# Attention masks multiplied in on GpSimd after the exponential, in place of a bias matmul on TensorE

## The chip, the cores and the metric

The kernel runs on the eight cores of one Trainium2 chip. Each core works alone on its share: one half of a prompt sequence (1,024 tokens, with the 128 tokens before it) and 16 of the 128 short sample sequences (8 new tokens each). No core waits for another. The metric is the device time in microseconds of the slowest core for one launch.

Each core has five engines with their own instruction queues: TensorE (PE, matrix products; loading its weights is shown as PEld), VectorE (DVE), ScalarE (ACT, activation functions), GpSimd (POOL) and SyncE (SP, which here only starts transfers). An engine executes its queue in program order, and waits on semaphores that other engines or transfers raise.

## The reference, cut to what matters

One layer of a decoder. The part around the change is sliding-window attention with a learned sink per head: 16 query heads, 4 key/value heads (4 query heads share one), 64 values per head, window 128, in blocks of 128 rows.

```
diff = qpos[:, :, None] - kpos[:, None, :]
mask = (diff >= 0) & (diff < WINDOW) & (kpos[:, None, :] >= 0)
s = einsum('bnqkgd,bnskd->bnkgqs', qb, kk) * (HEAD_DIM ** -0.5)
s = where(mask, s, MASK_VALUE)
m = maximum(max(s), sink)
e = exp(s - m)
p = e / (sum(e) + exp(sink - m))
o = einsum('bnkgqs,bnskd->bnqkgd', p, vv)
```

The kernel leaves out the maximum, which cancels: it forms exp(s), sums it, adds exp(sink) and divides. A masked position has to contribute nothing to the sum nor to the output. That can be had by adding a very negative number before the exponential, or by multiplying the exponential by 0.

Before the attention stand a normalization, one projection that gives queries, keys, values and the inputs of a convolution branch, and that branch; behind it the output projection, a squared-relu MLP of width 8,192 and a last normalization.

## The kernel before, in words

The program is written as a list of operations in one order. A helper (`Sched.add`) notes for each which tiles it reads and writes, and from that makes the semaphore waits; each engine gets its operations in the order in which they are written. Nothing is reordered. `S.barrier()` makes the next operation of every engine wait for all earlier work of all engines, transfers among them.

The stages on each core are: normalization, input projection for the convolution branch and the convolution; the query, key and value projections with the layer norm of the convolution between them; a barrier; attention; a barrier; output projection; the MLP in four slices of up and down projection; last normalization.

The attention stage first sets things up. GpSimd sets a scratch tile `rscr`, and issues three transfers, which also convert from float32 to bfloat16: `KcT`, the cached keys, and twice `Vcd`, the cached values (lines 792 to 795 of the kernel before, issued through the helper on line 265). VectorE builds five tiles `MB` of 128x512 (line 788): 0 where the mask allows, -30000 where not.

Then it goes through 36 items, 9 query blocks (the ninth is the samples) by 4 key/value heads. `attn_A` of an item computes scores and exponentials, `attn_B` the output and the division. The order is written as A(0), A(1), B(0), A(2), B(1), and so on: B of an item stands behind A of the next. Everything is double buffered by the item's parity `k`: score banks `sP` and `sC`, output banks `bO` and `bD` (together all 8 PSUM banks), the exponentials `PT` and the denominator `den`.

- A, on TensorE: for the current key block a matmul of `ident` by `MB` puts the bias into `sC` (line 813), and the score matmul adds to it (814). The same for the previous key block into `sP` (818, 819). For a sample item the second is the bias (824) and 16 small matmuls of 32 columns (826).
- A, on ScalarE: two exponentials from PSUM into `PT` (830, 832).
- B, on TensorE: values by `PT` into `bO` (841, 842; in sample items 847 and 16 small ones on 849), then `ones` by `PT` into `bD`, which sums over the keys (856, 857).
- B, on VectorE and ScalarE: `den` is `bD` plus the sink (888, VectorE); its reciprocal is formed on ScalarE as exp(-ln(x)) (890 and 891); VectorE multiplies `bO` by it into `AT`, in two halves (894).

So TensorE's queue reads A(i+1), B(i), A(i+2), B(i+1); ScalarE's reads exponentials of i+1, logarithm and exponential of `den` of i, exponentials of i+2; VectorE's reads `den`, `AT`, `AT` of one item after the other. GpSimd has nothing to do in the stage after its three transfers; its next operation is the load of a weight tile once the first quarter of the output projection is done.

Of the kernel before, what the change touches and what calls it, by code (L numbers as in the profile page):

```python
# [9 lines left out]
ALU = mybir.AluOpType  # L10

D = 2048
NCORES = 8
RECIP_MODE = "act"
NT_DVE = 11


# [166 lines left out]
def build_nc():  # L184
    nc = bass.Bass("TRN2", target_bir_lowering=False)
    S = Sched()
# [33 lines left out]
    with es:  # L220
# [23 lines left out]
        ident = alloc("ident", [128, 128], BF16)  # L244
        identf = alloc("identf", [128, 128], F32)
        ones = alloc("ones", [128, 128], BF16)
        masks = alloc("masks", [128, 5, 128], BF16)
# [86 lines left out]
        def norm_tr(blk, tb):  # L334
            k = blk % 3
            xb = xnb[k]
            for g in range(4):
# [20 lines left out]
              reads=["identf"], writes=["identf"])  # L358
# [7 lines left out]
              writes=["esink"])  # L366
# [432 lines left out]
        def attn_A(qbk, kvh):  # L799
            k = acnt[0] % 2  # L800
# [8 lines left out]
            mC = 3 if smp else 0  # L809
            mP = 4 if smp else (2 if qbk == 1 else 1)  # L810

            def qk_c(e):
                e.matmul(sC[:], ident[:], MB[mC][:], start=True, stop=False)
                return e.matmul(sC[:], KT[h0:h0 + 64, jp, qbk * 128:(qbk + 1) * 128], qrhs, start=False, stop=True)
            S.add("pe", qk_c, reads=qkeys + [("KT", qbk), ("MB", mC), "ident"], writes=[("pb", 2 + k)])
            if not smp:
                def qk_p(e):
                    e.matmul(sP[:], ident[:], MB[mP][:], start=True, stop=False)
                    return e.matmul(sP[:], KT[h0:h0 + 64, jp, (qbk - 1) * 128:qbk * 128], qrhs, start=False,
                                    stop=True)  # L820
                S.add("pe", qk_p, reads=qkeys + [("KT", qbk - 1), ("MB", mP), "ident"], writes=[("pb", k)])
            else:
                def qk_p(e):
                    ins = e.matmul(sP[:], ident[:], MB[mP][:], start=True, stop=False)
                    for s_ in range(16):
                        ins = e.matmul(sP[:, s_ * 32:(s_ + 1) * 32], KcT[h0:h0 + 64, s_, jp, :],
                                       QT[h0:h0 + 64, jp, 8, s_ * 32:(s_ + 1) * 32], start=False, stop=(s_ == 15))
                    return ins
                S.add("pe", qk_p, reads=qkeys + ["KcT", ("MB", mP), "ident"], writes=[("pb", k)])
            S.add("act", lambda e: e.activation(out=ptC[:], in_=sC[:], func=AF.Exp, scale=0.125),  # L830
                  reads=[("pb", 2 + k)], writes=[("PT", k, 1)])
            S.add("act", lambda e: e.activation(out=ptP[:], in_=sP[:], func=AF.Exp, scale=0.125),
                  reads=[("pb", k)], writes=[("PT", k, 0)])
            return (qbk, kvh, k, tq, bO, bD, ptP, ptC)

        def attn_B(ctx):
# [282 lines left out]
```

How the kernel before makes its waits and increments, by code:

```python
        def run(ename, eng, final=False):  # L129
            seen = {}
            for op in self.ops[ename]:
                need = {}
                for d in op.deps:
                    if d.dma:
                        s, v = d.dsem, d.dval
                    else:
                        s, v = csem[d.eng], d.semval
                    if need.get(id(s), (None, 0))[1] < v:
                        need[id(s)] = (s, v)
                if op.prewait is not None:
                    s, v = op.prewait
                    if need.get(id(s), (None, 0))[1] < v:
                        need[id(s)] = (s, v)
                for k, (s, v) in need.items():
                    if seen.get(k, 0) < v:
                        eng.wait_ge(s, v)
                        seen[k] = v
                ins = op.fn(eng)
                if op.dma:
                    ins.then_inc(op.dsem, 16)
                elif op.sig:
                    ins.then_inc(csem[ename], 1)
            if final:
                for k, (s, v) in finals.items():
                    if seen.get(k, 0) < v:
                        eng.wait_ge(s, v)
```

The softmax here doesn't subtract the row's maximum and nothing guards it: scores larger than these inputs give would overflow.

## Time and profile before

| what | value |
|---|---|
| time, median of 2 runs (lowest to highest) | 1941.23 us (1830.34 to 2052.11) |
| profiled execution, its own time | 1828.25 us |
| its span on the slowest core, core 3 | 1826.4 us |
| spans of the eight cores | 1812.9 to 1826.4 us |
| PE busy, share of the span, instructions | 1592.6 us, 87%, 8516 |
| DVE busy | 601.0 us, 33%, 1003 |
| ACT busy | 348.5 us, 19%, 614 |
| POOL busy | 66.2 us, 4%, 67 |
| attention stage in it | about 493 to 616 us |

The two runs shown lie 12% apart. The profiled execution agrees with the lower one. The span is counted from the first to the last instruction of one core; the execution's own time is 1.8 us longer.

A busy share is an average over stages that are bound by different things. The attention stage is 123 us of 1826 us, and in it no engine is busy all the time: the chain through it is made of short pieces on several engines. Times in rows are microseconds from the span's start. The busy time of a matmul record includes its latency, so that records of neighbouring matmuls overlap; the distance between starts tells how fast they follow each other. PEclk is the clock that TensorE was granted, 1.00 for 2.4 GHz and 0.50 for 1.2 GHz.

### The profile page before, as it was taken

The numbers are of one execution on the slowest core, as the hardware profiler recorded it, in microseconds if no ns is written. First come the engines' busy times: TensorE is split into PE (matmuls) and PEld (weight loads), VectorE is DVE, ScalarE is ACT, GpSimd is POOL, SyncE is SP. The second block draws the span as 40 slices with busy tenths as digits, with TensorE's granted clock in tenths as the row PEclk, the third lists the DMA queues.
The fourth block names the chain that finished last, engine by engine and source line by source line (L and its number), as shares of the span: only waits on it lengthen the run. The fifth ranks groups of instructions, "written<-read, shape, count | busy, mean of one in ns | idle before, by whom it ended". The sixth has DMA issues, their size and how long they took to land.

```text
span 1826.4 us, 21438 instructions; the slowest of 8 cores (1812.9 to 1826.4 us)
## 1 busy us (share of the span) xinstructions
PE 1592.6 (87%) x8516; PEld 810.8 (44%) x8516; DVE 601.0 (33%) x1003; ACT 348.5 (19%) x614; POOL 66.2 (4%) x67
## 2 busy tenths in 40 slices
PE   1589996488576798779999999999999999999994
PEld 1245553144222343346644466544566444665441
DVE  2449888144344222422122122111122211221124
ACT  3410000255367301421100011100011000111003
POOL 1000000000100000000000000000000000000000
PEclk9789998699799899889999999999999999999997
DMA  9604534633470456045435363525454343635234
GB/s 229 132 1 53 52 53 68 111 58 47 66 50 1 145 132 91 2 70 70 70 59 80 49 90 47 93 47 81 58 73 67 61 78 51 88 47 92 46 70 184
DMA packets 121107, 135.23 MB, mean 74 GB/s; under 512 B 18480, under 2 KB 116656, under 8 KB 116816
## 3 DMA queue, kind: packets, MB, share of 16 engines
q0 software_dynamic: 114864, 94.47, 37.3%
q1 hardware_dynamic: 6144, 39.37, 7.0%
q8 instruction: 69, 1.13, 0.3%
q14 instruction: 30, 0.25, 0.0%
HBM read 217.69 MB, written 15.99 MB: 128 GB/s over the span
## 4 chain that ended last, share of the span: by engine, by line
PE 75%; ACT 7%; issue 7%; DVE 6%; DMA 4%; SPq 0%; DVEq 0%; ACTq 0%
PE pb L960 27%; PE pb L990 26%; PE pb L406 7%; PE pb L928 6%; PE pb L486 3%; PE pb L680 3%; DMA ncs<-st_raw 2%; DVE den L888 1%; ACT den L890 1%; ACT den L891 1%; PE pb L344 1%; ACT xnb L1004 1%; DVE AT L894 1%; DMA W<-w_out 1%; ACT xnb L324 1%
## 5 line engine op out<-in xcount | busy, mean ns | idle before, releaser
L990 PE MATMUL pb<-W,AT 128*128 128x512 bf16 x2304 | 502.1, 381 | 12.9 <-DVE h L995 7.1
L960 PE MATMUL pb<-xT,W 128*128 128x384 bf16 x3072 | 501.7, 327 | 0.9 <-ACT xT L349 0.9
L960 PEld LDWEIGHTS pb<-xT,W 128*128 128x128 bf16 x3072 | 301.1, 98 | 201.1 <-issue 3.0
L990 PEld LDWEIGHTS pb<-W,AT 128*128 128x128 bf16 x2304 | 225.6, 98 | 289.0 <-issue 21.5
L968 ACT ACTIVATE rtmp<-pb 128x384 f32<-128x384 f32 x192 | 87.2, 489 | 793.8 <-PE pb L960 769.9
L971 DVE TENSOR_TENSOR AT<-rtmp 128x384 bf16<-128x384 f32 x192 | 101.6, 557 | 408.3 <-ACT rtmp L968 408.0
L995 DVE TENSOR_TENSOR h<-h,pb 128x512 f32<-128x512 f32 x144 | 99.0, 687 | 375.8 <-PE pb L990 375.8
L406 PE MATMUL pb<-xT,W 128*128 128x384 bf16 (+1 forms) x768 | 138.5, 341 | 4.9 <-ACT xnb2a L324 3.1
L928 PE MATMUL pb<-W,AT 128*128 128x512 bf16 x576 | 133.5, 395 | 6.9 <-DVE AT L894 5.1
L680 PE MATMUL pb<-W,xT 128*128 128x512 bf16 x448 | 104.5, 388 | 30.2 <-DVE rt L646 29.5
L467 DVE SCALAR_TENSOR_TENSOR acc<-UT,convp,acc 128x1024 f32<-128x1024 bf16 (+1 forms) x160 | 118.4, 811 | 0.0
L406 PEld LDWEIGHTS pb<-xT,W 128*128 128x128 bf16 x768 | 76.7, 101 | 63.3 <-issue 12.8
L928 PEld LDWEIGHTS pb<-W,AT 128*128 128x128 bf16 x576 | 57.8, 101 | 79.9 <-issue 18.8
L680 PEld LDWEIGHTS pb<-W,xT 128*128 128x128 bf16 x448 | 43.2, 100 | 82.6 <-issue 37.6
L344 PE MATMUL pb<-ident,xnb 128*128 128x128 bf16 x208 | 24.0, 263 | 60.2 <-DVE xT L352 32.1
L486 PE MATMUL pb<-UT,diag 128*128 128x512 bf16 x320 | 73.5, 385 | 2.6 <-DVE yT L507 2.6
L933 DVE TENSOR_TENSOR h<-h,pb 128x512 f32<-128x512 f32 x36 | 24.7, 686 | 83.5 <-PE pb L928 57.2
L486 PEld LDWEIGHTS pb<-UT,diag 128*128 128x128 bf16 x320 | 31.4, 98 | 40.5 <-issue 5.3
L894 DVE TENSOR_TENSOR AT<-pb,den 64x256 bf16<-64x256 f32 x72 | 30.4, 422 | 56.7 <-ACT den L891 56.2
L344 PEld LDWEIGHTS pb<-ident,xnb 128*128 128x128 bf16 x208 | 15.9, 113 | 68.9 <-issue 67.6
L412 ACT ACTIVATE sig<-pb 128x384 f32<-128x384 f32 (+1 forms) x24 | 12.0, 500 | 167.9 <-PE pb L406 161.6
L1004 ACT ACTIVATE xnb<-h 128x2048 bf16<-128x2048 f32 x9 | 17.2, 1910 | 124.7 <-DVE h L995 124.7
(120 smaller groups left out, 782.2 us busy)
## 6 DMA issues: line engine op xcount, KB each, us to landing
W<-w_up POOLq DMA_DIRECT2D x16, 2048.0 KB, 19.1
W<-w_down POOLq DMA_DIRECT2D x16, 2048.0 KB, 15.3
xs<-xin SPq DMA_DIRECT2D x10, 1024.0 KB
h<-xin SPq DMA_DIRECT2D x9, 1024.0 KB
y<-h SPq DMA_DIRECT2D x9, 1024.0 KB
W<-w_in POOLq DMA_DIRECT2D x8, 1024.0 KB, 28.0
W<-w_out POOLq DMA_DIRECT2D x4, 2048.0 KB, 16.1
W<-w_in POOLq DMA_DIRECT2D x3, 2048.0 KB, 18.5
```

The costliest lines, as they stand in the source:

```text
L344: ins = e.transpose(pbf(bank)[:, j, :], xb[:, c * 128:(c + 1) * 128], ident[:])
L406: ins = e.matmul(bank[:, 0:n], Wt[:, kc, col:col + 128], xT[:, kc, t0:t1], start=(kc == 0), stop=(kc == 15))
L467: S.add("dve", lambda e, src=src, dst=dst, wj=wj: e.scalar_tensor_tensor(out=dst, in0=src, scalar=wj, in1=dst, op0=ALU.mult, op1=ALU.add), ...
L486: ins = e.matmul(bank[:, 0:512], dg[:, j, :], ut[:, tau0 - 30 + j:tau0 - 30 + j + 512], start=(j == NT_DVE), stop=(j == 30))
L680: ins = e.matmul(bank[:], xT[:, kc, b * 128:(b + 1) * 128], Wt[:, kc, :], start=(kc == 0), stop=(kc == 15))
L894: S.add("dve", lambda e, hs=hs: e.tensor_tensor(out=outs[hs], in0=in0s[hs], in1=in1s[hs], op=ALU.mult), reads=[("pb", 4 + k)] + [("den", k ...
L928: ins = e.matmul(bank[:], AT[:, c, (b - 1) * 128:b * 128], Wt[:, c, :], start=(c == 0), stop=(c == 15))
L960: ins = e.matmul(banks[tg][:, 0:384], Wt[:, kc, fc * 128:(fc + 1) * 128], xT[:, kc, 128 + tg * 384:128 + (tg + 1) * 384], start=(kc == 0), ...
L968: S.add("act", lambda e, r=r, bank=banks[tg]: e.activation(out=r[:], in_=bank[:, 0:384], func=AF.Relu), reads=[("pb", 3 * k + tg)], writes ...
L971: S.add("dve", lambda e, r=r, fcg=fcg, tg=tg: e.tensor_tensor(out=AT[:, fcg, tg * 384:(tg + 1) * 384], in0=r[:], in1=r[:], op=ALU.mult), r ...
L990: ins = e.matmul(bank[:], AT[:, c, (b - 1) * 128:b * 128], Wt[:, c, :], start=(c == 0), stop=(c == 15))
L995: S.add("dve", lambda e, hv=hv, bank=bank: e.tensor_tensor(out=hv, in0=hv, in1=bank[:], op=ALU.add), reads=[("pb", 6 + k), ("h", b, dg)], ...
```

## The change

The bias matmuls go: each score matmul now starts its own accumulation in the bank. In their place GpSimd multiplies each `PT` tile in place by the mask (1 or 0, bfloat16, broadcast over the four heads) after ScalarE has written the exponential. The `MB` tiles are still built, and the score matmuls still wait for them. Everything behind it is unchanged.

```diff
--- before.py
+++ after.py
@@ -12,6 +12,7 @@
 D = 2048
 NCORES = 8
 RECIP_MODE = "act"
+MASK_MODE = "pool"
 NT_DVE = 11
 
 
@@ -809,28 +810,52 @@
             mC = 3 if smp else 0
             mP = 4 if smp else (2 if qbk == 1 else 1)
 
+            pe_mask = (MASK_MODE == "pe")
+
             def qk_c(e):
-                e.matmul(sC[:], ident[:], MB[mC][:], start=True, stop=False)
-                return e.matmul(sC[:], KT[h0:h0 + 64, jp, qbk * 128:(qbk + 1) * 128], qrhs, start=False, stop=True)
+                if pe_mask:
+                    e.matmul(sC[:], ident[:], MB[mC][:], start=True, stop=False)
+                return e.matmul(sC[:], KT[h0:h0 + 64, jp, qbk * 128:(qbk + 1) * 128], qrhs, start=not pe_mask,
+                                stop=True)
             S.add("pe", qk_c, reads=qkeys + [("KT", qbk), ("MB", mC), "ident"], writes=[("pb", 2 + k)])
             if not smp:
                 def qk_p(e):
-                    e.matmul(sP[:], ident[:], MB[mP][:], start=True, stop=False)
-                    return e.matmul(sP[:], KT[h0:h0 + 64, jp, (qbk - 1) * 128:qbk * 128], qrhs, start=False,
+                    if pe_mask:
+                        e.matmul(sP[:], ident[:], MB[mP][:], start=True, stop=False)
+                    return e.matmul(sP[:], KT[h0:h0 + 64, jp, (qbk - 1) * 128:qbk * 128], qrhs, start=not pe_mask,
                                     stop=True)
                 S.add("pe", qk_p, reads=qkeys + [("KT", qbk - 1), ("MB", mP), "ident"], writes=[("pb", k)])
             else:
                 def qk_p(e):
-                    ins = e.matmul(sP[:], ident[:], MB[mP][:], start=True, stop=False)
+                    ins = None
+                    if pe_mask:
+                        ins = e.matmul(sP[:], ident[:], MB[mP][:], start=True, stop=False)
                     for s_ in range(16):
                         ins = e.matmul(sP[:, s_ * 32:(s_ + 1) * 32], KcT[h0:h0 + 64, s_, jp, :],
-                                       QT[h0:h0 + 64, jp, 8, s_ * 32:(s_ + 1) * 32], start=False, stop=(s_ == 15))
+                                       QT[h0:h0 + 64, jp, 8, s_ * 32:(s_ + 1) * 32], start=not pe_mask,
+                                       stop=(s_ == 15) or not pe_mask)
                     return ins
                 S.add("pe", qk_p, reads=qkeys + ["KcT", ("MB", mP), "ident"], writes=[("pb", k)])
             S.add("act", lambda e: e.activation(out=ptC[:], in_=sC[:], func=AF.Exp, scale=0.125),
                   reads=[("pb", 2 + k)], writes=[("PT", k, 1)])
             S.add("act", lambda e: e.activation(out=ptP[:], in_=sP[:], func=AF.Exp, scale=0.125),
                   reads=[("pb", k)], writes=[("PT", k, 0)])
+            if not pe_mask:
+                if not smp:
+                    vC = ptC[:].rearrange("p (i t) -> p i t", i=4)
+                    vP = ptP[:].rearrange("p (i t) -> p i t", i=4)
+                    mCv = masks[:, mC, :].unsqueeze(1).to_broadcast([128, 4, 128])
+                    mPv = masks[:, mP, :].unsqueeze(1).to_broadcast([128, 4, 128])
+                else:
+                    vC = ptC[:].rearrange("p (s i t) -> p s i t", i=4, t=8)
+                    vP = ptP[:].rearrange("p (a t) -> p a t", t=8)
+                    mCv = masks[:, 3, :].rearrange("p (s t) -> p s t", t=8).unsqueeze(2).to_broadcast(
+                        [128, 16, 4, 8])
+                    mPv = masks[:, 4, 0:8].unsqueeze(1).to_broadcast([128, 64, 8])
+                S.add("pool", lambda e: e.tensor_tensor(out=vC, in0=vC, in1=mCv, op=ALU.mult),
+                      reads=[("PT", k, 1), "masks"], writes=[("PT", k, 1)])
+                S.add("pool", lambda e: e.tensor_tensor(out=vP, in0=vP, in1=mPv, op=ALU.mult),
+                      reads=[("PT", k, 0), "masks"], writes=[("PT", k, 0)])
             return (qbk, kvh, k, tq, bO, bD, ptP, ptC)
 
         def attn_B(ctx):
```

In the changed kernel the diff's lines stand lower: the score matmuls are on 818 and 825, the two multiplications on 855 and 857, the matmuls of B on 866, 867, 881 and 882.

TensorE's queue in the steady part of the attention stage, in the kernel before. `MB` are the bias tiles, `PT_1` the exponentials of the current block and `PT_0` those of the previous one:

```order
L841 MATMUL pb<-PT_1_95,Vd 128x512
L842 MATMUL pb<-PT_0_94,Vd 128x512
L856 MATMUL pb<-PT_1_95,ones 128x512
L857 MATMUL pb<-PT_0_94,ones 128x512
L813 MATMUL pb<-MB_99,ident 128x512
L814 MATMUL pb<-QT,KT 128x512
L818 MATMUL pb<-MB_100,ident 128x512
L819 MATMUL pb<-QT,KT 128x512
L841 MATMUL pb<-PT_1_93,Vd 128x512
```

The same place in the changed kernel, with the semaphores that an instruction waits for:

```order
L866 MATMUL pb<-PT_1_95,Vd 128x512 [waits cs_pool]
L867 MATMUL pb<-PT_0_94,Vd 128x512
L881 MATMUL pb<-PT_1_95,ones 128x512
L882 MATMUL pb<-PT_0_94,ones 128x512
L818 MATMUL pb<-QT,KT 128x512 [waits cs_act]
L825 MATMUL pb<-QT,KT 128x512 [waits cs_act]
L866 MATMUL pb<-PT_1_93,Vd 128x512 [waits cs_pool,cs_dve]
```

Eight matmuls per item became six, and the first matmul of B waits for GpSimd (`cs_pool`) where it waited for ScalarE.

GpSimd's queue at the start of the attention stage in the changed kernel, again with the waits:

```order
L776 MEMSET rscr 128x512 [waits cs_pe,cs_act,cs_dve,ds_pool5,ds_pool4,ds_sp7,ds_sp6,ds_sp5,ds_sp4,ds_sp3,ds_sp2,ds_sp1,ds_sp0,ds_sp11,ds_sp10,ds_sp9,ds_sp8]
L266 DMA KcT<-ckT 128x4096
L266 DMA Vcd<-cvK 128x64x64 x2
L855 TENSOR_TENSOR PT_1_93<-PT_1_93,masks 128x512 [waits cs_act]
L857 TENSOR_TENSOR PT_0_92<-PT_0_92,masks 128x512 [waits cs_act]
L855 TENSOR_TENSOR PT_1_95<-PT_1_95,masks 128x512 [waits cs_act]
L857 TENSOR_TENSOR PT_0_94<-PT_0_94,masks 128x512 [waits cs_act]
```

The 72 multiplications of the 36 items stand behind the transfers `KcT` and `Vcd`, two for each item; before, nothing stood there but the next weight load.

## Rows read from the trace of the kernel before

**Rows 1.** Chain that ended last, near 550 us: start, us, what

```profile
549.68 0.70 DVE den L888
...
550.47 0.64 ACT den L890
...
551.19 0.64 ACT den L891
```

**Rows 2.** Groups, 494 to 617 us: count, busy us, mean ns, idle before

```profile
L888 DVE TENSOR_TENSOR den<-pb,esink 128x512 f32<-128x512 f32 x36 | 24.9, 692 | 9.2 <-PE pb L857 8.1
...
L813 PE MATMUL pb<-MB,ident 128*128 128x512 bf16 x36 | 14.5, 404 | 14.4 <-DVE MB L788 14.4
...
L818 PE MATMUL pb<-MB,ident 128*128 128x512 bf16 x32 | 13.1, 410 | 0.0
...
L824 PE MATMUL pb<-MB,ident 128*128 128x512 bf16 x4 | 1.6, 390 | 0.0
```

**Rows 3.** Timeline of one item in the steady part: start, us, engine, line, instruction

```profile
524.67 0.69 DVE L888 TENSOR_TENSOR den<-pb,esink 128x512 f32<-128x512 f32 x1
...
525.45 0.63 ACT L890 ACTIVATE den<-den 128x512 f32<-128x512 f32 x1 [0.80 <-DVE den L888]
...
526.17 0.63 ACT L891 ACTIVATE den<-den 128x512 f32<-128x512 f32 x1
...
526.71 0.58 ACT L830 ACTIVATE PT<-pb 128x512 bf16<-128x512 f32 x1
...
526.91 0.86 DVE L894 TENSOR_TENSOR AT<-pb,den 64x256 bf16<-64x256 f32 x2 [1.55 <-ACT den L891]
...
527.19 0.59 ACT L832 ACTIVATE PT<-pb 128x512 bf16<-128x512 f32 x1
527.79 0.69 DVE L888 TENSOR_TENSOR den<-pb,esink 128x512 f32<-128x512 f32 x1
...
528.03 0.38 PE L841 MATMUL pb<-PT,Vd 128*128 128x512 bf16 x1 [0.93 <-ACT PT L832]
...
528.67 0.38 PE L857 MATMUL pb<-PT,ones 128*128 128x512 bf16 x1
```

**Rows 4.** Timeline of the stage's first B, and the last `den`

```profile
499.79 0.59 PE L841 MATMUL pb<-PT,Vd 128*128 128x512 bf16 x1 [0.19 <-ACT PT L832]
...
501.02 0.63 PE L857 MATMUL pb<-PT,ones 128*128 128x512 bf16 x1
...
501.76 0.69 DVE L888 TENSOR_TENSOR den<-pb,esink 128x512 f32<-128x512 f32 x1 [7.31 <-PE pb L857]
...
612.50 0.69 DVE L888 TENSOR_TENSOR den<-pb,esink 128x512 f32<-128x512 f32 x1
```

**Rows 5.** GpSimd's timeline at the start of the attention stage

```profile
494.16 2.76 POOL L265 DMA_DIRECT2D Vcd<-cvK  x1 [0.20 <-issue]
...
511.76 2.74 POOL L265 DMA_DIRECT2D Vcd<-cvK  x1 [14.84 <-issue]
```

**Rows 6.** Groups of GpSimd by shape, whole span: count, busy us, mean ns, idle

```profile
L775 POOL MEMSET rscr<- 128x512 f32 x1 | 0.5, 524 | 15.8 <-DMA W<-w_out 15.8
L356 POOL TENSOR_SCALAR_AFFINE_SELECT identf<-identf 128x128 f32<-128x128 f32 x1 | 0.3, 287 | 0.2 <-POOL identf L355 0.2
...
L185 POOL MEMSET const-float32-0.0<- 128x1 f32 x1 | 0.1, 98 | 0.5 <-issue 0.5
```

**Rows 7.** Stretches: bounds, us, busy us (count) by engine, PEclk, DMA share, GB/s

```profile
98.00:102.00 4.00, 2.64 (x14) 1.32 (x13) 0.42 (x1) 1.19 (x2) 0.00 (x0) 0.50 0.01 4
500.00:504.00 4.00, 4.00 (x9) 0.90 (x8) 0.69 (x2) 1.99 (x5) 0.00 (x0) 0.50 0.93 105
504.00:508.00 4.00, 4.00 (x14) 1.18 (x12) 1.67 (x4) 2.37 (x5) 0.00 (x0) 0.79 2.41 154
608.00:612.00 4.00, 1.21 (x19) 0.63 (x19) 1.93 (x4) 2.61 (x5) 0.00 (x0) 0.94 0.00 0
```

## The prediction

> **What bounds the kernel now.** The chain that ended last was read first, then the groups and the timeline of the stage that the change touches, then GpSimd's own timeline. The page's table of engines says that TensorE is busy 87% of the span, which would make removed matmuls a gain. In the attention stage it is not so: there the chain runs den, logarithm, exponential, `AT`, den, on VectorE and ScalarE [rows 1], and no matmul is on it in the steady part. The reader should follow one item [rows 3]. Its den starts at 524.67, the next at 527.79: 3.12 us per item. Between them stand den 0.69, ln 0.63, exp 0.63 and two halves of `AT`, 0.86, with about 0.1 us from one engine to another (525.45 after 525.36, 526.91 after 526.80). Over the stage den goes from 501.76 to 612.50, 35 steps in 110.74 us [rows 4], 3.16 each; the excess over 3.12 lies in the first few items. TensorE idles 0.93 us before each B for ScalarE's exponential [rows 3], so it has room already.
>
> What is slack, and what has none, comes from the same rows. Call the start of den(i) T. ScalarE's two exponentials of item i+2 start at T+2.04 and T+2.52 and end at T+2.62 and T+3.11; B(i+2) starts at T+3.36 (528.03); its fourth matmul starts 0.64 later and takes 0.38; den can follow 0.11 after a last matmul (501.76 after 501.02+0.63) [rows 3, 4]. So den(i+2) could start at T+4.49, but VectorE takes it at T+6.24. The slack is 1.75 us per item, and whatever is put between exponential and B uses it up first.
>
> **What the change removes.** 36+32+4 bias matmuls [rows 2]. Neighbours follow each other in 0.21 us (528.03 to 528.67 in three steps, [rows 3]), so that is 72 x 0.21 = 15 us of TensorE's time. None of it is on the chain: taken at 0, below that bounded by the two bias matmuls of item 0, ahead of the first exponential, 1 us, which is hidden behind the stall that follows. Building `MB` stays.
>
> **What it adds, first: a stall at the stage's start.** The multiplications stand in GpSimd's queue behind `KcT` and both `Vcd` transfers. The first `Vcd` is issued at 494.16, the second only starts at 511.76, after 14.84 us in which GpSimd does nothing that shows, and ends at 514.50 [rows 5]. Before, nobody waited for that: `Vcd` is first read near 600 us. Now item 0's `PT` is multiplied from about 514.6. B(0) started at 499.79 and den(0) at 501.76 [rows 4].
>
> The price M of one multiplication (two inputs, one output, 512 elements, bfloat16) has no row. Bounds: one written stream of 512 elements is 0.52 us, and with 0.10 for one element it is 0.83 ns per element; one in, one out is 0.287 for 128 elements, (0.287-0.098)/127 = 1.49 ns per element, so 0.86 us for 512 [rows 6]. A second input cannot be cheaper than none: low end 0.86. Twice the one-in-one-out time is the high end, 1.62. I take one more stream on top of the nearest row: (1.49+0.83) x 512 + 98 = 1.29 us.
>
> By the Trainium skill (GPSIMD Engine Reference, Performance versus the Vector engine) a two-input elementwise operation pops about one element in 2.6 cycles, because both inputs share one read port; as an estimate from that page M would be some 1.2 us, and the forecast 3 us lower. The same page has ordinary elementwise work belong on VectorE, which speaks against this change. No run so far shows a two-input operation on GpSimd.
>
> So item 0's two multiplications end at 514.6 + 2.58 = 517.2, B(0) starts 0.25 later at 517.4. TensorE has then been idle since A(1) and has the low clock, as it had at 500 to 504 [rows 7]; with it B takes 1.97 us to den (501.76 less 499.79) [rows 4]. den(0) moves from 501.76 to 519.4: **17.6 us**.
>
> **Second: latency in each item.** The first multiplication starts at T+2.77 (0.15 after the first exponential), both end at T+2.77+2M, B follows 0.25 later, den 1.13 later at the high clock (0.64+0.38+0.11), 1.97 at the low one. So den(i+2) is at T+4.15+2M, or T+4.99+2M, and per item it is half of that: with M = 1.29, 3.37 us at the high clock and **3.79 us** at the low one, against 3.12. GpSimd itself is busy 2.58 us of them, so it isn't the bound: the latency is. At the high clock M would be hidden up to (6.24-4.15)/2 = 1.05 us, at the low one up to 0.63.
>
> **Which clock.** Before, the clock was low from the barrier on, TensorE was busy without a pause from 500 to 504, and the clock rose in 504 to 508 [rows 7]. It had eight matmuls per item for that. The changed stage starts with 12 matmuls in one piece (B(0), A(2), B(1), A(3)), about 5 us,, which may or may not raise the clock; after that six matmuls per item, 0.41 us apart at the low clock (499.79 to 501.02 in three steps, [rows 4]), 2.5 us in 3.79. A row that resembles this, 2.64 us busy in 4 at 98 to 102, is at the low clock. Should the clock rise, six matmuls at 0.21 are 1.3 us in 3.37; at 608 to 612, with 1.21 busy in 4, the clock was falling [rows 7]. The cores meet their stalls at different moments and the slowest of eight counts, so one that stays low sets the time. I take the low clock for the slowest core.
>
> **Sum** against the profiled execution (1828.25 us; the median of the two runs, 1941.23, is of one like it, 1830.34, and one 12% above, which I leave aside): 17.6 at the start. Then 35 steps of 3.79 instead of 110.74 in all: 132.7 - 110.7 = 21.9. The four sample items have 16 small matmuls in B, up to 0.35 us longer each: with half per step, 0.7. The barrier behind, the output projection and the MLP are the same work shifted; their first matmuls were at the low clock already. 1828.25 + 17.6 + 21.9 + 0.7 = **1868 us**, 2.2% slower. I give 1867, since M can also be a little lower.
>
> **Rivals.**
>
> (a) The forecast: stall, and low clock in the slowest core. With M from 1.1 to 1.6 it gives 1860 to 1880 (each 0.1 us of M is 3.5 us over 35 steps and 0.2 at the start). Chance 0.50; about 0.3 of it above 2%.
>
> (b) Stall, but the high clock holds on every core: 17.6 + 35 x 3.37 - 110.7 + 0.7 = 25.5, 1854 us; with M at 0.86 the old loop of 3.12 binds again and only the stall stays, 1844. For it: the 5 us piece of work; against it: the thin work later. Chance 0.26, nearly all within 2%.
>
> (c) GpSimd's multiplication is far slower than the rows suggest, 2 us or more (bfloat16, operands in pieces of 8 in the samples). At M = 2.0: (4.99+4.0)/2 = 4.5 us per item, 35 x 4.5 - 110.7 = 46.8, and 19 at the start: 1894. Chance 0.10.
>
> (d) VectorE and GpSimd hold each other up, and the chain's own pieces get longer: three VectorE instructions per item, each behind half a multiplication, 3 x 0.6 = 1.9 us per item, some 60 us on the stall: above 1900. Nothing in the rows speaks for it; GpSimd did nothing beside VectorE here. Chance 0.05. The Trainium skill (SBUF — State Buffer, Who interferes with whom) has a VectorE instruction with two SBUF inputs contend with one of GpSimd that reads SBUF; by that rule it would not come, since den and `AT` have one input in PSUM. No run so far shows it.
>
> (e) Not slower: the pause before the second `Vcd` doesn't hold GpSimd's queue, so that the multiplications run in it, and M is at most 1.05. Then both costs are hidden, the loop of 3.12 stays, and the time is 1828 to 1832. It decides at one point: whether the first multiplication starts near 499 or at 514.6. Against it: the queue is in order and the second `Vcd` is ahead. Chance 0.08. That the masks were not applied on GpSimd at all is excluded by the queue's order, which has the 72 instructions.
>
> A gain has no mechanism: the chain in rows 1 contains nothing that was removed. I leave it 0.01.
>
> **Range and chances.** (a) and (b) hold 0.76, from 1844 to 1880. To leave out no more than 2 in 10 the range takes in (b) to its low end and the lower half of (c): 1843 to 1892. 2% of 1828 is 36.6 us, about what a measurement of this kernel can tell from no change; the line is at 1865. Slower by over 2%: 0.31 of (a), 0.02 of (b), (c) 0.10, (d) 0.05 and some weight for M above 1.29, together 0.50. Within 2%: 0.49. Faster: 0.01.
>
> **What would show it.** First multiplication after 511.76+2.74 on the slowest core, den(0) 17 to 18 us later than the barrier's distance before; if it starts right after the exponential, the stall was wrong. Distance of den in the steady part 3.79 with the granted clock at 0.50, or 3.37 at 1.00; TensorE waiting for GpSimd before B, no longer for ScalarE. Mean of the multiplication near 1.29; at 1.05 and less with the high clock, the step on latency is wrong. The rest of the program, from the output projection on, should take as long as before; if it doesn't, something that I costed at nothing has moved.

## The result, and the profile after

| | kernel before | changed kernel |
|---|---|---|
| median of the runs (lowest to highest) | 1829.56 us (1825.53 to 2052.11, 10 runs) | 1861.43 us (1858.63 to 2131.33, 11 runs) |
| profiled execution, its own time | 1828.25 us | 1858.63 us |
| its span on the slowest core | 1826.4 us, core 3 | 1856.8 us, core 1 |
| spans of the eight cores | 1812.9 to 1826.4 us | 1845.5 to 1856.8 us |
| mean granted clock of the cores | 0.952 to 0.956 | 0.917 to 0.922 |
| PE, POOL instructions | 8516, 67 | 8444, 139 |

The ratio is 1.0188, with a 95% interval of 1.0156 to 1.0219: the changed kernel is 1.9% slower. The forecast was 1867 us, which is 37 us above the median that ten runs now give for the kernel before; measured are 32 us more. The 1941.23 us with which the prediction began was the median of two runs, one of them disturbed by a state of the chip that any kernel can meet, and such runs are left out of the ratios and of e12's time below. The forecast of 1867 stands below 1941.23, but it was worked out against the 1828.25 of the profiled execution and means a slower kernel.

Where the 32 us are can be read from two distances on every core. The first goes from the first `MB` tile, with which VectorE starts the attention stage, to the first den; the second goes over the 35 steps from the first den to the last.

| us | kernel before, 8 cores | changed, 8 cores | changed, core 1 |
|---|---|---|---|
| stage's start to den(0) | 8.66 to 8.70 | 22.9 to 25.5 | 24.5 |
| den(0) to den(35) | 110.0 to 112.2 | 125.9 to 126.5 | 126.5 |
| den(35) to the end | 1211.6 to 1214.9 | 1211.9 to 1214.0 | 1214.0 |

The first grew by 15.8 us on core 1, the second by 15.8 us against core 3 before [rows 4], and the rest of the program is the same. The slowest core of the changed kernel happened to enter the stage 1.3 us earlier, so that 15.8 + 15.8 - 1.3 = 30.3 us stand against 30.4 us in the spans.

**The start.** GpSimd's timeline, core 1 of the changed kernel (start, us, engine, line, instruction, idle time before it and who ended that):

```profile
492.85 2.76 POOL L266 DMA_DIRECT2D Vcd<-cvK  x1 [0.20 <-issue]
509.14 2.74 POOL L266 DMA_DIRECT2D Vcd<-cvK  x1 [13.53 <-issue]
511.90 1.16 POOL L855 TENSOR_TENSOR PT<-PT,masks 128x512 bf16<-128x512 bf16 x1
513.01 1.15 POOL L857 TENSOR_TENSOR PT<-PT,masks 128x512 bf16<-128x512 bf16 x1
```

and the other engines in the same stretch:

```profile
514.30 0.58 PE L866 MATMUL pb<-PT,Vd 128*128 128x512 bf16 x1 [19.20 <-POOL PT L857]
...
515.54 0.63 PE L882 MATMUL pb<-PT,ones 128*128 128x512 bf16 x1
...
516.28 0.69 DVE L913 TENSOR_TENSOR den<-pb,esink 128x512 f32<-128x512 f32 x1 [23.14 <-PE pb L882]
```

The second `Vcd` transfer waits as in [rows 5], and the first multiplication starts 0.02 us after it (509.14 + 2.74 = 511.88). TensorE has waited 19.2 us for it, VectorE 23.1 us. The multiplications follow each other in 1.11 us; their record, 1.15, includes a little overlap. B(0) then takes 1.98 us to den, which is the low clock's value in [rows 4].

**The steady part.** The chain that ended last, core 1, over two items (start, us, what):

```profile
559.78 0.70 DVE den L913
...
560.56 0.64 ACT den L915
...
561.82 0.59 ACT PT L839
...
562.54 0.40 POOL PT L855
562.93 0.71 issue
563.65 1.16 POOL PT L857
564.81 0.24 issue
565.05 0.59 PE pb L866
...
567.02 0.70 DVE den L913
```

One turn of this chain is 567.02 - 559.78 = 7.24 us and serves two items: 3.62 us each. It is another loop than in [rows 1]. den of item i holds up ScalarE's exponentials of item i+2, they hold up GpSimd, GpSimd holds up B, and B den(i+2). `AT` isn't in it. The item between, at 562.90, comes 3.12 us after its neighbour, the old distance, and the next 4.12 us after that:

```profile
562.90 0.69 DVE L913 TENSOR_TENSOR den<-pb,esink 128x512 f32<-128x512 f32 x1
...
565.05 0.59 PE L866 MATMUL pb<-PT,Vd 128*128 128x512 bf16 x1 [1.30 <-POOL PT L857]
...
567.02 0.69 DVE L913 TENSOR_TENSOR den<-pb,esink 128x512 f32<-128x512 f32 x1 [1.02 <-PE pb L882]
```

The stage as groups (count, busy us, mean ns, idle before and whom it waited for) and as stretches (busy us and count of PE, PEld, DVE, ACT, POOL; PEclk; DMA share; GB/s), core 1:

```profile
L855 POOL TENSOR_TENSOR PT<-PT,masks 128x512 bf16<-128x512 bf16 x36 | 41.1, 1142 | 48.1 <-ACT PT L839 48.1
...
L919 DVE TENSOR_TENSOR AT<-pb,den 64x256 bf16<-64x256 f32 x72 | 30.4, 422 | 56.4 <-ACT den L916 55.9
L913 DVE TENSOR_TENSOR den<-pb,esink 128x512 f32<-128x512 f32 x36 | 24.9, 692 | 41.0 <-PE pb L882 40.4
...
L866 PE MATMUL pb<-PT,Vd 128*128 128x512 bf16 x32 | 18.7, 586 | 43.7 <-POOL PT L857 43.7
```

```profile
516.00:520.00 4.00, 3.92 (x9) 0.69 (x8) 2.13 (x4) 2.23 (x4) 1.33 (x2) 0.50 2.40 154
560.00:600.00 40.00, 31.73 (x68) 6.12 (x66) 17.36 (x34) 24.63 (x45) 24.49 (x23) 0.50 0.00 1
```

The matmul records show 586 to 631 ns, those of [rows 2] 390 to 410: TensorE has the low clock, and it had it on all eight cores almost throughout (three cores had one stretch of 3 to 4 us above it, between 508 and 523 us). den is 692 ns in both kernels, and the two halves of `AT` take 0.86 us as in [rows 3].

### The profile page after: what moved, and what is told of

It is laid out like the page before. It is cut to its first block, busy times and chain, and to the rows that moved or that the text cites. A ratio compares the mean times of both kernels' runs of the same rounds, so it can differ in the third digit from the quotient of the medians.

```text
span 1856.8 us, 21573 instructions; the slowest of 8 cores (1845.5 to 1856.8 us)
## 1 busy us (share of the span) xinstructions
PE 1607.5 (87%) x8444; PEld 805.8 (43%) x8444; DVE 601.2 (32%) x1003; ACT 348.5 (19%) x614; POOL 146.8 (8%) x139
## 3 DMA queue, kind: packets, MB, share of 16 engines
q8 instruction: 68, 1.11, 0.2%
## 4 chain that ended last, share of the span: by engine, by line
PE 75%; issue 8%; ACT 6%; DVE 4%; DMA 4%; POOL 2%; SPq 0%; ACTq 0%; DVEq 0%; POOLq 0%
PE pb L985 27%; PE pb L1015 25%; PE pb L407 7%; PE pb L953 6%; PE pb L487 3%; PE pb L681 3%; DMA ncs<-st_raw 2%; POOL PT L857 1%; PE pb L345 1%; ACT xnb L1029 1%; DMA xs<-xin 1%; ACT xnb L325 1%; DMA W<-w_out 1%; DVE den L913 1%; ACT den L915 1%
## 5 line engine op out<-in xcount | busy, mean ns | idle before, releaser
L681 PE MATMUL pb<-W,xT 128*128 128x512 bf16 x448 | 104.4, 388 | 30.4 <-DVE rt L647 29.5
L266 POOL DMA_DIRECT2D W<-w_up x16 | 18.3, 1142 | 529.3 <-PE pb L985 256.7
L266 POOL DMA_DIRECT2D W<-w_down x16 | 18.3, 1141 | 486.5 <-PE pb L1015 245.9
L866 PE MATMUL pb<-PT,Vd 128*128 128x512 bf16 x32 | 18.7, 586 | 43.7 <-POOL PT L857 43.7
L919 DVE TENSOR_TENSOR AT<-pb,den 64x256 bf16<-64x256 f32 x72 | 30.4, 422 | 56.4 <-ACT den L916 55.9
## 6 DMA issues: line engine op xcount, KB each, us to landing
W<-w_down POOLq DMA_DIRECT2D x16, 2048.0 KB, 14.2
```

Of the source, the lines that this page charges most:

```text
L266: return S.add(q, lambda e: e.dma_start(out=out, in_=in_), reads=reads, writes=writes, dma=True)
L681: ins = e.matmul(bank[:], xT[:, kc, b * 128:(b + 1) * 128], Wt[:, kc, :], start=(kc == 0), stop=(kc == 15))
```

## The experiments

Each of them is the changed kernel or the kernel before with one edit; e6, e8, e11 and e12 join several. The last two columns are the two distances of the table above, over the eight cores. Ratios are against runs of the kernel before on the same chip in the same session: its median was 1829.0 us beside e1 to e4, 1829.3 us beside e5 to e8 and 1832.3 us beside e9 to e12. In this last group its times lie further apart (1826 to 1847 us), so the intervals are wide; against 1829.56 us e10 would be at 0.983.

| kernel | median us | ratio (95%) | start to den(0) | den(0) to den(35) |
|---|---|---|---|---|
| e1_first_item_only | 1843.81 | 1.0082 (1.0066 to 1.0098) | 23.0 to 25.9 | 110.7 to 112.7 |
| e2_second_load_later | 1846.11 | 1.0094 (1.0076 to 1.0112) | 10.0 to 10.1 | 126.7 to 128.0 |
| e3_matmuls_kept | 1850.59 | 1.0116 (1.0100 to 1.0132) | 22.9 to 26.2 | 113.2 to 116.5 |
| e4_no_masks | 1827.27 | 0.9986 (0.9976 to 0.9997) | 8.1 to 8.2 | 110.0 to 110.1 |
| e5_half_width | 1841.71 | 1.0077 (1.0055 to 1.0099) | 22.2 to 24.9 | 110.2 to 110.3 |
| e6_both | 1839.30 | 1.0060 (1.0040 to 1.0080) | 10.6 | 116.0 to 122.6 |
| e7_reorder_before | 1814.93 | 0.9930 (0.9912 to 0.9947) | 8.7 | 96.0 to 100.6 |
| e8_reorder_after | 1847.74 | 1.0109 (1.0093 to 1.0125) | 10.0 | 127.6 to 128.4 |
| e9_masks_on_dve | 1852.10 | 1.0103 (1.0038 to 1.0168) | 8.7 | 137.0 to 137.1 |
| e10_reorder_sum_first | 1798.02 | 0.9802 (0.9718 to 0.9886) | 7.8 | 78.0 to 83.5 |
| e11_all_moves_after | 1808.63 | 0.9866 (0.9813 to 0.9918) | 9.2 | 86.5 to 93.7 |
| e12_scalar_order | 1802.35 (two runs) | 0.9833 (0.9750 to 0.9917) | 7.8 | 85.7 to 87.5 |

**The stall alone.** The masks go through GpSimd in item 0 only, the other 35 items keep their bias matmuls.

```diff
-            pe_mask = (MASK_MODE == "pe")
+            pe_mask = not (qbk == 1 and kvh == 0)
```

> Only item 0 has its masks multiplied on GpSimd; the other 35 keep the bias matmuls. Theory S (two separate costs: a stall behind the second Vcd transfer, 14 to 17 us, and latency in each item, (4.99+2x1.11)/2 = 3.61 us against 3.12 at the low clock): the stall alone, 1829.6 + 15 to 17 = 1845 to 1847 us, den to den after that as in the kernel before, 3.12 to 3.16 us on average. Rival L (the loss is the low clock that six instead of eight matmuls leave, and GpSimd's queue costs nothing): no change, 1830. Rival Q (GpSimd's start-up, some us for its first multiplication): a change of 2 to 6 us.

Measured: 1843.81 us, 15 us more than before and 1 us below what was expected. Core 5, the slowest, GpSimd and then VectorE:

```profile
510.82 2.74 POOL L266 DMA_DIRECT2D Vcd<-cvK  x1 [14.99 <-issue]
513.57 1.16 POOL L855 TENSOR_TENSOR PT<-PT,masks 128x512 bf16<-128x512 bf16 x1
```

```profile
521.81 0.69 DVE L913 TENSOR_TENSOR den<-pb,esink 128x512 f32<-128x512 f32 x1 [0.77 <-PE pb L882]
524.94 0.69 DVE L913 TENSOR_TENSOR den<-pb,esink 128x512 f32<-128x512 f32 x1
```

Two multiplications of 72 cost half of the whole loss. den(0) is as late as in the changed kernel, and after a first step of 3.86 us (517.95 to 521.81) the old loop of 3.13 us runs.

**The wait alone taken away.** The second `Vcd` transfer stands behind the two multiplications of the 13th item; it is first read near 600 us in the kernel before.

```diff
-        for dup in range(2):
+        def vcd_load(dup):
...
+        vcd_load(0)
...
             ctx = attn_A(*it)
+            if it == (4, 0):
+                vcd_load(1)
```

> All masks on GpSimd, but the second Vcd transfer is issued after the multiplications of item 12 instead of ahead of those of item 0. Theory S: den(0) comes about 9 us after the bias tiles are built, as in the kernel before, where it was 23 to 25; den to den stays near 3.61; the 2.74 us of the later issue cost 1 to 3 us once. 1829.6 + 15 + 2 = 1845 to 1848 us. Rival L: nothing changes against the changed kernel, 1860. A third way: the later transfer waits in GpSimd's queue again, as it did before for 12 to 15 us, and the stall only moves: 1858 to 1862.

Measured: 1846.11 us, as expected. den(0) comes 10.0 us after the stage's start instead of 24.5, and the 35 steps take 1 us more than in the changed kernel. Core 3, GpSimd at the start and where the transfer now stands:

```profile
498.32 1.15 POOL L856 TENSOR_TENSOR PT<-PT,masks 128x512 bf16<-128x512 bf16 x1 [1.85 <-ACT PT L840]
...
543.90 2.80 POOL L266 DMA_DIRECT2D Vcd<-cvK  x1
546.73 1.16 POOL L856 TENSOR_TENSOR PT<-PT,masks 128x512 bf16<-128x512 bf16 x1
```

The first multiplication now waits for ScalarE, and the transfer for nothing. So the 12 to 15 us belong to its place right behind the first one. The two costs add up: e1 has the stall alone and is 14.8 us above the kernel before, e2 has the rest and is 17.1 above, together 31.9 of the 32.

**The clock.** The bias matmuls stay, but the score matmul that follows starts the bank anew, so that their result counts for nothing and the masks still come from GpSimd.

```diff
-                if pe_mask:
-                    e.matmul(sC[:], ident[:], MB[mC][:], start=True, stop=False)
+                e.matmul(sC[:], ident[:], MB[mC][:], start=True, stop=not pe_mask)
```

> All masks on GpSimd, and the bias matmuls stay in the queue as ballast: each writes its bank, and the score matmul behind it overwrites it. Theory S: eight matmuls per item bring back the high clock after the start, and the formula (4.15+2x1.11)/2 gives 3.19 us per item; the stall stays: 1829.6 + 16 + 35 x (3.19-3.16) = 1846 to 1849 us, so more work on TensorE is some 12 to 14 us faster than less. A rival (the latency of the multiplications alone, whatever the clock): 3.6 us per item, 1860.

Measured: 1850.59 us, 11 us less than the changed kernel with 72 matmuls more, and 2 us above the expected range. Core 3, one stretch (columns as above) and VectorE:

```profile
560.00:600.00 40.00, 26.97 (x99) 8.70 (x100) 18.88 (x38) 28.25 (x52) 27.86 (x25) 1.00 0.00 1
```

```profile
526.81 0.69 DVE L910 TENSOR_TENSOR den<-pb,esink 128x512 f32<-128x512 f32 x1
...
530.09 0.69 DVE L910 TENSOR_TENSOR den<-pb,esink 128x512 f32<-128x512 f32 x1 [0.18 <-PE pb L879]
...
533.22 0.69 DVE L910 TENSOR_TENSOR den<-pb,esink 128x512 f32<-128x512 f32 x1
```

The clock is 1.00, and two items take 533.22 - 526.81 = 6.41 us: 3.2 each. All eight cores came to the high clock, between 510 and 543 us; until then a step could be 3.87 us long.

**No masks.** The multiplications are left out as well.

> The bias matmuls are gone and so are the multiplications: no mask at all is applied. Theory S: the removed matmuls are worth nothing and the low clock alone is hidden, since den could follow at T+3.36+1.97 = 5.33 us of 6.24: 3.12 us per item, 1827 to 1831 us, granted clock 0.50 through most of the stage. Rival L: at the low clock each item takes about 0.4 us more, 1843. If removed matmuls were a gain of their own (72 x 0.21 = 15 us): 1815.

Measured: as before, within 0.1 to 0.2%. Core 2:

```profile
520.00:600.00 80.00, 70.78 (x195) 15.63 (x197) 38.47 (x76) 57.11 (x103) 0.00 (x0) 0.50 0.05 4
```

```profile
528.77 0.69 DVE L910 TENSOR_TENSOR den<-pb,esink 128x512 f32<-128x512 f32 x1
...
531.90 0.69 DVE L910 TENSOR_TENSOR den<-pb,esink 128x512 f32<-128x512 f32 x1
```

This experiment says two things. The removed matmuls are worth at most 0.24% (4 us) where they stood. What there is shows in the table: the start is 0.5 us shorter (8.1 against 8.7), without the two bias matmuls ahead of the first exponential, and the steps take 110.0 to 110.1 us on every core, against up to 112.2 in the kernel before, where TensorE at the low clock sets the first few steps. And the clock falls because they are gone, multiplications or not; by itself that costs nothing, since the loop of 3.13 us doesn't run through TensorE. It costs only together with the multiplications, which use up the slack.

**Half the multiplication.** Each handles 256 of 512 columns.

```diff
+                hC, hP = ptC[:, 0:256], ptP[:, 0:256]
...
+                S.add("pool", lambda e: e.tensor_tensor(out=gC, in0=gC, in1=aC, op=ALU.mult),
```

> As the changed kernel, but each multiplication covers only the first 256 of 512 columns; the other half gets no mask. Theory S: M falls to about 0.6 us, (4.99+1.2)/2 = 3.1 us, below the old loop's 3.12, so that the loop of VectorE and ScalarE binds again although the clock stays low; only the stall is left: 1829 + 14 to 16 = 1843 to 1846 us. If latency were not hidden up to a threshold but paid in proportion, half of the 15 us per-item cost would stay: 1851.

Measured: 1841.71 us, 1 us below the expected range. The stall stays, 13.5 to 16.3 us of it, and the steps are the old ones, at the low clock. Core 4:

```profile
561.76 0.67 POOL L867 TENSOR_TENSOR PT<-PT,masks 128x256 bf16<-128x256 bf16 x1 [1.84 <-ACT PT L839]
...
562.14 0.69 DVE L925 TENSOR_TENSOR den<-pb,esink 128x512 f32<-128x512 f32 x1
...
562.38 0.67 POOL L869 TENSOR_TENSOR PT<-PT,masks 128x256 bf16<-128x256 bf16 x1
```

From start to start a multiplication takes 0.62 us. The prediction had put the point up to which it is hidden at the low clock at 0.63, and the next den, at 565.28, comes after 3.14 us. 512 columns take 0.49 us more than 256, so some 0.13 us of the 1.11 is fixed and the rest 1.9 ns per element.

**Both repairs.** e2 and e3 together.

> The changed kernel with both remedies at once: second Vcd transfer after item 12, and the bias matmuls kept as overwritten ballast. Theory S: nothing is left but 0.03 to 0.07 us per item and the late issue: 1830 to 1835 us. If the two costs overlapped or a third one were there, it would stay above 1838.

Measured: 1839.3, outside of what was expected. The start is nearly repaired (10.6 us against 8.7 before): item 0's own two multiplications still stand ahead of the first B, and the expectation had left these 1.9 us out. The steps take 116 to 118 us on six cores and 122.6 on cores 0 and 6. The late transfer keeps GpSimd busy for 2.8 us, TensorE waits for it, the step there is 5.7 us long instead of 3.3, and the clock falls; on core 0 it was low again from 560 to 577 us, without a transfer near. Core 0, then core 3:

```profile
562.00:576.00 14.00, 14.00 (x30) 3.23 (x28) 6.09 (x12) 7.50 (x14) 8.61 (x8) 0.50 0.00 1
```

```profile
562.00:576.00 14.00, 9.80 (x37) 3.21 (x37) 6.90 (x14) 10.12 (x19) 9.28 (x9) 1.00 0.00 0
```

The two cores ran the same program; why one fell and the other didn't stays open. In its stretch core 0 was at the low clock though TensorE was busy without a pause (14.00 of 14 us), and its steps there took 3.87 us: at the low clock eight matmuls set the pace.

**Another order on VectorE.** Here the old loop of [rows 1] was attacked in the kernel before: `AT` of an item is queued behind den of the next, so that den no longer waits for ln, exp and `AT` of its neighbour.

```diff
-            for hs in range(2):
...
+            def attn_C():
+                for hs in range(2):
...
-                attn_B(prev_ctx)
+                nxt_C = attn_B(prev_ctx)
+                if prev_C is not None:
+                    prev_C()
+                prev_C = nxt_C
```

> The kernel before, with one thing moved: the two AT instructions of item i stand behind den of item i+1 in VectorE's queue, so that VectorE no longer sits idle while ScalarE forms the reciprocal. Theory: what binds the stage is that loop; without it ScalarE's four instructions or TensorE's eight matmuls (2.03 us by the timeline) bind, 2.3 to 2.5 us per item against 3.12: 1829 - 35 x 0.7 = 1802 to 1808 us. Rival: another wait takes its place (banks, PT buffers) and less than 8 us are gained.

Measured: 0.7% faster, less than expected. Core 7:

```profile
545.30 0.69 DVE L888 TENSOR_TENSOR den<-pb,esink 128x512 f32<-128x512 f32 x1 [1.28 <-PE pb L857]
...
546.90 0.38 PE L841 MATMUL pb<-PT,Vd 128*128 128x512 bf16 x1 [0.54 <-DVE AT L895]
...
548.04 0.69 DVE L888 TENSOR_TENSOR den<-pb,esink 128x512 f32<-128x512 f32 x1 [1.28 <-PE pb L857]
```

2.74 us per item. What the expectation lacked is the wait on the second row: the values matmul writes the bank that `AT` of two items before still reads, and `AT` now comes later.

The same move was made in the changed kernel, with the later `Vcd` transfer.

> The same move on the changed kernel, together with the later second Vcd transfer. GpSimd needs 2.22 us per item; the round through exponential, two multiplications and B until the PT buffer is free again is 0.57+0.15+2.22+0.25+1.97 = 5.2 us for two items at the low clock, 2.6 us per item, 2.2 at the high one: 1806 to 1816 us, that is faster than before, but not faster than the same move with the masks on TensorE.

Measured: 1847.74, no gain over e2. This expectation was wrong in its mechanism, in two places. Its round leaves out den, ln and exp of item i, which stand in ScalarE's queue ahead of the exponentials of item i+2; the chain of the changed kernel, shown above, has them. And the wait of e7 comes in here as well. Core 1:

```profile
551.64 0.85 DVE L921 TENSOR_TENSOR AT<-pb,den 64x256 bf16<-64x256 f32 x2
...
552.63 0.58 PE L867 MATMUL pb<-PT,Vd 128*128 128x512 bf16 x1 [0.75 <-DVE AT L921]
```

27 of the 32 values matmuls on this line waited for `AT` last, 4 for GpSimd. den at 551.03, `AT`, B and the next den at 554.61 make a loop of 3.58 us per item, as long as the one that the move was to shorten.

**The masks on VectorE.** Both multiplications go to VectorE's queue.

```diff
-                S.add("pool", lambda e: e.tensor_tensor(out=vC, in0=vC, in1=mCv, op=ALU.mult),
+                S.add("dve", lambda e: e.tensor_tensor(out=vC, in0=vC, in1=mCv, op=ALU.mult),
```

> The changed kernel with the 72 multiplications on VectorE instead of GpSimd. Theory S: no stall behind the Vcd transfers, den(0) about 9 us after the bias tiles. But VectorE is in the loop that binds: its queue reads masks(i+2), den(i+1), and the masks wait for exponentials that end at T+3.11, just when AT(i) ends, so that an item takes 3.12 + 2m. With m of 0.3 us (bfloat16, both inputs in SBUF) 3.7 us per item and 1829 + 35 x 0.58 = 1848 to 1852 us. If m is like the 0.69 of a 512-column float32 instruction: 4.5 us, 1877. A rival (the faster engine simply hides them in its idle time, which is half of the item): 1829.

Measured: 1852.10, the upper end of what was expected. Core 3:

```profile
561.15 0.43 DVE L855 TENSOR_TENSOR PT<-PT,masks 128x512 bf16<-128x512 bf16 x1
561.49 0.42 DVE L857 TENSOR_TENSOR PT<-PT,masks 128x512 bf16<-128x512 bf16 x1
561.94 0.69 DVE L913 TENSOR_TENSOR den<-pb,esink 128x512 f32<-128x512 f32 x1
```

One takes 0.34 us from start to start, a third of GpSimd's. But VectorE's queue is in the loop, so they are paid in full, 561.94 - 561.15 = 0.79 us per item (3.92 instead of 3.13), while the stall is gone. Against the changed kernel the median is 9 us lower. Between the slowest cores of the two profiled executions the spans differ by 7.2 us: the start is 15.8 us shorter, the steps are 10.5 us longer, core 3 entered the stage 1.6 us earlier, and the remaining 0.3 lie behind the last den. What it gains comes from not standing behind the transfer, not from the quicker engine.

**The sum first.** On e7, the `ones` matmuls go ahead of the values matmuls, so that den waits for nothing of `bO` and `AT` has longer, and den gets a third tile.

```diff
-        den = [alloc("den%d" % i, [128, 512], F32) for i in range(2)]
+        den = [alloc("den%d" % i, [128, 512], F32) for i in range(3)]
...
+            S.add("pe", dn, reads=[("PT", k, 0), ("PT", k, 1), "ones"], writes=[("pb", 6 + k)])
...
-            dk = den[k]
+            kd = bcnt[0] % 3
+            bcnt[0] += 1
+            dk = den[kd]
```

> The kernel before with AT of item i behind den of item i+1 (as in e7), and besides the two matmuls of the sum ahead of the two with the values, with a third den tile. In e7 TensorE waited for AT before B, 0.54 us per item, since the values matmul needs the output bank that AT reads; the sum doesn't. Theory: 2.25 (ScalarE's four instructions back to back, 0.48+0.5+0.72+0.54) to 2.4 us per item, 1829 - 25 to 30 = 1799 to 1805 us. Rival: the bank was not what held e7 at 2.73: unchanged from it, 1815.

Measured: 1798.02, the fastest of all, 1 us below the expected range. It is 2.0% faster than the kernel before by the runs beside it (interval 1.1 to 2.8%), and 1.7% against the median of 1829.56. Core 5:

```profile
559.62 0.69 DVE L892 TENSOR_TENSOR den<-pb,esink 128x512 f32<-128x512 f32 x1 [0.76 <-PE pb L843]
...
561.83 0.69 DVE L892 TENSOR_TENSOR den<-pb,esink 128x512 f32<-128x512 f32 x1 [0.76 <-PE pb L843]
```

2.21 us per item. ScalarE's four operations there start at 559.92, 560.40, 560.88, 561.60 and again at 562.14, and before none of them does the profile show idle time: ScalarE is the bound now.

A last move, ScalarE's exponentials of item i+2 ahead of ln and exp of item i, took something back.

> As e10, and ScalarE's exponentials of item i+2 ahead of the logarithm and exponential of den of item i. With masks on TensorE nothing is between exponential and B, so this order should buy nothing more than e10: 1799 to 1806 us, and 2 to 4 us more if the new wait of the exponentials for B(i), whose PT tile they overwrite, comes late.

Measured: 1801.47 and 1803.22 us, against 1794.86 to 1798.46 of e10. The steps take 85.7 to 87.5 us instead of 78.0 to 83.5. A loss of 2 to 4 us had been allowed for, from a wait for the PT tile. The trace shows another wait: `AT` comes later now that the reciprocal stands behind the exponentials, and in every other item the values matmul waits for it, as in e7 (core 1: 0.58 us at 551.22).

The same moves with the masks on GpSimd and the later `Vcd` transfer:

> Masks on GpSimd with all moves: second Vcd transfer later, AT behind the next den, sum first, and ScalarE's exponentials of item i+2 ahead of the reciprocal of item i. e8 had shown 3.65 us per item because the chain den, ln, exp, exponentials of i+2, multiplications, B, den of i+2 stayed as it was. Here the reciprocal leaves it; what remains is exponential, two multiplications and B until the PT tile is free: 0.57+0.15+2.22+0.25+2.0 = 5.2 us for two items, 2.6 us per item at the low clock, 2.25 at the high one: 1829 + 2 - 35 x (0.56 to 0.9) = 1801 to 1812 us, now faster than before with the masks still on GpSimd. If the multiplications' latency could not be hidden by order, it would stay above 1840.

Measured: 1808.63. Core 7:

```profile
561.80 1.16 POOL L856 TENSOR_TENSOR PT<-PT,masks 128x512 bf16<-128x512 bf16 x1 [0.16 <-ACT PT L840]
...
562.91 1.15 POOL L858 TENSOR_TENSOR PT<-PT,masks 128x512 bf16<-128x512 bf16 x1
...
564.02 1.15 POOL L856 TENSOR_TENSOR PT<-PT,masks 128x512 bf16<-128x512 bf16 x1
```

In this piece GpSimd works without a pause, two multiplications being 2.22 us; over the stage a step on core 7 takes 93.7/35 = 2.68 us. The expectation names one of the two waits that held e8; this kernel is without both, the one for `AT` by the sum first. So the masks on GpSimd can be hidden in good part, and the kernel then beats the one before. The bias on TensorE is still better, by 6.3 us in the same order (e12) and by 10.6 us in the order of e10. The clock went up and down here: from 550 to 590 us the cores were granted 0.81 to 0.93, with six matmuls per item as in the changed kernel, but mostly in 2.2 to 2.9 us.

## Why the prediction came out as it did, point by point

**What bounds: right.** The removed matmuls were costed at 0. With nothing in their place the time is 0.9986 of before (e4). That holds at the high clock, which the kernel before has from the first few steps on; at the low one eight matmuls set 3.87 us per item, as is shown at the end.

**The stall: right, sized 11% too high.** Forecast 17.6 us, measured 14.2 to 16.9 over the cores and 15.8 on the slowest; e1 has it alone, e2 has it gone. Two things made it smaller: the pause before the second transfer was 13.5 us on the slowest core against 14.8 in [rows 5], and the two multiplications took 2.3 us instead of 2.6.

**The step that failed: the price M of one multiplication, mis-sized.** Forecast 1.29 us between bounds of 0.86 and 1.62, measured 1.11 (1.15 in the record). I had put one more written stream on top of the one-in-one-out row of [rows 6], 1.49 + 0.83 = 2.32 ns per element; measured are 1.9 (e5), so all that was put on top is worth 0.4 and not 0.83. The row was of another operation, in float32, so that this isn't the price of the second input alone. The estimate worked out from the Trainium skill (GPSIMD Engine Reference, Performance versus the Vector engine), from its 2.6 cycles per element, was 1.2 us, nearer than the rows came, and the trace stands a little below it. With M = 1.11 the prediction's own formula gives (4.99 + 2.22)/2 = 3.61 us per item, 35 x 3.61 = 126.2 us; measured are 126.5. The term was 21.9 and is 15.8. Together with the stall that is 7.9 us too much. With the 0.7 us for the samples, which cost nothing (below), and the 1.3 us by which the slowest core entered the stage earlier it is the 9.8 us between the sum's 1868.45 and the 1858.63 of the profiled execution, to 0.1 us.

**The formula: right.** It rests on the low clock (the chain of the changed kernel), holds at the high one with 4.15 in place of 4.99 (3.19 against 3.20 in e3), and says where the cost is hidden (M = 0.62 against a limit of 0.63 in e5).

**The clock: right, for a reason that I hadn't separated.** I gave 0.50 against 0.26 for the low clock on the slowest core. It was low on all of them. The 12 matmuls in one piece after the stall didn't raise it to stay: three cores had the short stretch named above. That the missing matmuls are the cause, and not the waiting for GpSimd, is shown by e3 and e4: with the matmuls and the multiplications it is high, with neither it is low. Eight matmuls don't make it sure, though: core 1 in e3 once and cores 0 and 6 in e6 twice fell back to the low clock for some 17 us. 11 of the 32 us hang on the clock.

**The rivals.** (b), the high clock everywhere, fell; e3, built to be that case, gave 1850.6 against its 1854. (c), 2 us or more per multiplication, fell with M. (d), VectorE and GpSimd holding each other up, has no sign: 692 ns and 0.86 us as before, with GpSimd busy 61% of the time beside them. The Trainium skill (SBUF — State Buffer, Who interferes with whom) says that a VectorE instruction of this kind with at most one input in SBUF doesn't contend with GpSimd, and the trace agrees. (e), not slower, fell at the point named: the first multiplication started at 511.90 and not near 499. The small matmuls of the samples were given 0.7 us. The trace shows none of it: on core 1 the four steps into the samples took 14.3 us, and two turns of the loop are 14.5.

**Where I was wrong after it** were e6, e7 and e8; e1, e3, e5 and e10 missed their ranges by 1 to 2 us. In e7 I took away a wait without asking who reads the bank next, in e8 I did so again and left three operations out of the chain that the trace had shown, and in e6 I forgot item 0 and took the clock for settled.

## What to carry to other kernels

Find the loop that sets the distance of two items before counting what an engine is relieved of: the 72 matmuls here were worth next to nothing, and the operations put between two engines cost their latency beyond a slack that the rows give, divided by the two items that the loop serves. Then look at what stands in the new engine's queue ahead of the added work; half of this loss was a wait for a transfer that nobody had minded before. And ask which clock the relieved TensorE will have.

## What the runs showed of the hardware beyond that

A second `Vcd` transfer right behind the first one in GpSimd's queue waits: 13.5 us here. The tile's summary in the changed kernel gives the two transfers' times to landing as

```profile
DMA to landing us min/median/max: 11.9/13.9/15.9
```

and 492.85 + 15.9 is 508.8, where the second one starts at 509.14. This is no chance: on all eight cores of the kernel before, the changed kernel and the eight experiments that leave the second transfer in its place, it starts 0.39 us after the landing of the first, after pauses of 11.9 to 15.3 us. In e2, 50 us after the first, there was no wait. It isn't so for any two transfers: the first `Vcd` starts 0.20 us behind `KcT`, which lands 8 to 11 us later. What makes the difference stays open, and it wasn't tried with transfers of another size.

TensorE with more work was quicker. Six matmuls per item left it at 1.2 GHz (PEclk 0.50) through the stage, eight gave it 2.4 GHz for most of it, and the eight had the shorter stage: 113 to 117 us against 126. The number per item isn't all that decides: in e11 six of them in 2.2 to 2.9 us had the high clock for 51 to 84% of the steps' time, by core. And the eight are quicker only while the clock is high. Core 1 of the kernel before, with the low clock until 509.8 us:

```profile
500.31 0.69 DVE L888 TENSOR_TENSOR den<-pb,esink 128x512 f32<-128x512 f32 x1 [0.77 <-PE pb L857]
...
504.18 0.69 DVE L888 TENSOR_TENSOR den<-pb,esink 128x512 f32<-128x512 f32 x1 [0.77 <-PE pb L857]
```

That is 3.87 us per item with no gap between the matmuls, more than the 3.62 of the changed kernel, which has six. From 511 us on nearly all steps were 3.13.

A multiplication of 512 bfloat16 elements per partition, one input broadcast, takes 1.11 us on GpSimd and 0.34 us on VectorE from start to start.
